# V and K projections in split precision: the third product in bf16 instead of float32r

**Profiler page.** One profiled execution on the slowest core, in us unless ns is written; L12 is line 12 of the kernel. 1 busy time (PEld: TensorE's weight loads), 2 busy tenths in 40 slices (PEclk: granted clock), 3 DMA queues, 4 the chain that ended last, 5 costly groups with the idle time before them and its releaser, 6 DMA issues.

```text
span 381.7 us, 7380 instructions; the slowest of 8 cores (378.7 to 381.7 us)
## 1 busy us (share of the span) xinstructions
PE 365.0 (96%) x2896; PEld 336.9 (88%) x2897; DVE 230.2 (60%) x461; ACT 185.2 (49%) x393; POOL 50.1 (13%) x113
## 2 busy tenths in 40 slices
PE   7899999999999999999999999999999999999991
PEld 6897787879999998878986999999999999989881
DVE  1659999976988854856545424154444444568773
ACT  3287544218456658486654211343333333656551
POOL 0033030000200000000000000202323232440111
PEclk9999999999999999999999999999999999999997
DMA  7998367306800004999997528988899889999801
GB/s 192 322 349 269 112 221 218 113 0 182 258 3 0 2 1 121 291 312 335 337 302 231 167 73 226 299 264 248 267 281 276 279 288 259 284 304 317 266 2 59
DMA packets 24993, 79.52 MB, mean 208 GB/s; under 512 B 4088, under 2 KB 5240, under 8 KB 24448
## 3 DMA queue, kind: packets, MB, share of 16 engines
q1 hardware_dynamic: 24816, 78.92, 66.3%
q10 hardware_dynamic: 144, 0.14, 0.1%
HBM read 77.43 MB, written 1.62 MB: 207 GB/s over the span
## 4 chain that ended last, share of the span: by engine, by line
PE 72%; DVE 14%; ACT 5%; DMA 4%; issue 3%; SPq 0%; POOL 0%; DVEq 0%; ACTq 0%
PE bank L1272 32%; PE bank L1326 12%; PE bank L1262 7%; DVE flo L1175 4%; PE bank L1506 2%; PE bank L1421 2%; PE bank L1412 2%; PE bank L1498 2%; PE bank L1400 2%; PE bank L1433 2%; DMA ring<-in_wstream 2%; DMA x<-in_x 2%; PE bank L1448 2%; PE bank L1380 1%; ACT fhi L866 1%
## 5 line engine op out<-in xcount | busy, mean ns | idle before, releaser
L1272 PE MATMUL bank<-xn,ring 128*128 128x140 f32 x656 | 78.3, 283 | 0.0
L1272 PEld LDWEIGHTS bank<-xn,ring 128*128 128x128 f32 x656 | 78.2, 190 | 0.0
L1272 PE MATMUL bank<-h,ring 128*128 128x140 f32 (+1 forms) x544 | 73.7, 293 | 1.2 <-issue 1.0
L1272 PEld LDWEIGHTS bank<-h,ring 128*128 128x128 f32 x544 | 70.8, 190 | 2.3 <-issue 1.8
L1212 DVE SCALAR_TENSOR_TENSOR cvt<-bank,prm,cvt 128x138 f32<-128x138 f32 x84 | 30.3, 360 | 40.5 <-ACT cvt L883 39.0
L1028 DVE SCALAR_TENSOR_TENSOR c_sb<-u_sb,prm,c_sb 128x170 f32<-128x170 f32 x120 | 39.1, 389 | 0.0
L1175 DVE TENSOR_TENSOR flo<-ring,fhi 128x1024 bf16<-128x1024 f32 x22 | 25.9, 1220 | 9.6 <-ACT fhi L866 9.6
L1326 PE MATMUL bank<-hhi,whi 128*128 128x384 f32 (+1 forms) x96 | 31.5, 328 | 0.0
L1326 PE MATMUL bank<-hhi,wlo 128*128 128x384 f32 (+1 forms) x96 | 31.3, 326 | 0.0
L1326 PE MATMUL bank<-hlo,whi 128*128 128x384 f32 (+1 forms) x96 | 31.3, 326 | 0.0
L1506 PE MATMUL bank<-gparts,fhi 128*128 128x276 f32 x176 | 29.8, 304 | 1.4 <-POOL gparts L612 0.9
(11 more groups left out here) (182 smaller groups left out, 572.0 us busy)
## 6 DMA issues: line engine op xcount, KB each, us to landing
ring<-in_wstream SPq DMA_DIRECT2D x117, 512.0 KB, 6.1
xst<-in_xw SPq DMA_DIRECT2D x8, 512.0 KB, 4.0
ck<-in_ck SPq DMA_DIRECT2D x4, 1024.0 KB, 11.0
cv<-in_cv SPq DMA_DIRECT2D x4, 1024.0 KB, 12.2
x<-in_x SPq DMA_DIRECT2D x2, 400.0 KB, 5.7
prm<-in_prm SPq DMA_DIRECT2D x1, 767.5 KB, 9.9
x<-in_x SPq DMA_DIRECT2D x1, 560.0 KB, 10.1
ring<-in_wstream SPq DMA_DIRECT2D x2, 256.0 KB, 6.5
```

The source lines that it names most:

```text
L1272: mm = pe.matmul(out_of(name)[:, at:at + n], chunk(c, k), x[:, k, :], start=(k == 0), stop=(k == KT - 1))
```

**Old kernel.**

| What | Value |
|---|---|
| time, median of 3 runs | 384.02 us (384.01 to 385.15) |
| the profiled execution's own time | 383.52 us |
| its span on the slowest core | 381.7 us |
| TensorE matmul busy | 365.0 us (96%) |
| VectorE busy | 230.2 us (60%) |
| ACT busy | 185.2 us (49%) |
| POOL busy | 50.1 us (13%) |
| V jobs of tiles 0 to 7 | 36.6 to 83.4 us |
| Q jobs, to the first K matmul | 83.4 to 92.7 us |
| K jobs | 92.7 to 144.4 us |
| granted TensorE clock in these stages | 1.00 |

**Computes.**

```python
h = rmsnorm(x, norm1_g)                     # 1024 prompt tokens + 64 sample tokens, D = 1024
proj = h @ w_in + b_in                      # float32
q, k, v, glu_a, glu_b, g_attn, g_conv = jnp.split(proj, SPLITS, axis=-1)   # k and v: 512 columns each
k = rmsnorm(k.reshape(b, t, N_HEADS, HEAD_DIM), k_norm_g)
v = v.reshape(b, t, N_HEADS, HEAD_DIM)
# then: stick-breaking attention over k and v, a convolution branch, gates, and a ConvFFN
```

**Modification.**

`wlo`, the low part of the weights, is written in bf16, and POOL makes a bf16 copy of the high part of each token tile (`hfirst` for tiles 0 to 5, `hlast` for the rest, which lies where the token preparation had its buffers). The product of high tokens and low weights uses these two. For each pair of k-tiles a job now has four float32r matmuls and then two in bf16. The number of matmuls and their columns stay the same. V waits for a tile's copy ahead of its first bf16 matmul, and K for all nine copies.

```diff
--- before.py
+++ after.py
@@ -49,6 +49,8 @@
 KGROUPS = [(0, 384), (384, 768), (768, TW)]
 
 WARM_UP = 14
+
+HB = 6 * P
 
 NSLOT = 8
 W_FRONT, W_Q, W_K, W_GATE, W_CONV, W_ATTN, W_OUT, W_UP, W_DOWN = np.cumsum(
@@ -301,6 +303,7 @@
         krk = place("krk", [P, 2, 384], zone=zb)
         ksq_parts = place("ksq_parts", [P, 2, 2, 384], F32R, zone=zb)
         bonesr = place("bonesr", [P, P], F32R, zone=zb)
+        hlast = place("hlast", [P, KT, TW - HB], BF16, zone=zb)
         zc = [at_a]
         wT = place("wT", [P, 4, KT, P], zone=zc)
         x140 = place("x140", [P, KT, CN], zone=zc)
@@ -310,7 +313,8 @@
         hhi = place("hhi", [P, KT, TW], F32R, zone=zk)
         hlo = place("hlo", [P, KT, TW], F32R, zone=zk)
         whi = place("whi", [P, 4, KT * P], F32R, zone=zk)
-        wlo = place("wlo", [P, 4, KT * P], F32R, zone=zk)
+        wlo = place("wlo", [P, 4, KT * P], BF16, zone=zk)
+        hfirst = place("hfirst", [P, KT, HB], BF16, zone=zk)
         ze = [at_k]
         ck = place("ck", [P, PAIRS, PAST], zone=ze)
         cv = place("cv", [P, PAST // P, AW], zone=ze)
@@ -360,6 +364,7 @@
         quarter_done, half_done, hs_done = sem("quarter_done"), sem("half_done"), sem("hs_done")
         sq_done, ssum_done, sd_done, rs_done = sem("sq_done"), sem("ssum_done"), sem("sd_done"), sem("rs_done")
         h_done, hhi_done, hlo_done, own_done = sem("h_done"), sem("hhi_done"), sem("hlo_done"), sem("own_done")
+        hb_done = sem("hb_done")
         init_done, const_done, v_done = sem("init_done"), sem("const_done"), sem("v_done")
         sig_glu, sig_masked, u_glu, u_done, tap_done = sem("sig_glu"), sem("sig_masked"), sem("u_glu"), sem("u_done"), sem("tap_done")
         ksq_hi, ksq_lo, ksq_done, ksd_done, krk_done, qk_done = sem("ksq_hi"), sem("ksq_lo"), sem("ksq_done"), sem("ksd_done"), sem("krk_done"), sem("qk_done")
@@ -405,6 +410,10 @@
 
         def cols_of(t):
             return P if t < NT - 1 else DEC
+
+        def bf16_of(c0, c1):
+
+            return hfirst[:, :, c0:c1] if c1 <= HB else hlast[:, :, c0 - HB:c1 - HB]
 
         def chunk(c, tile=0, n=P):
             return ring[:, c % NSLOT, P * tile:P * tile + n]
@@ -553,19 +562,32 @@
                 pool.tensor_tensor(sig[:, m, :], sig[:, m, :], par("uvalid", 0, UN), ALU.mult).then_inc(sig_masked, 1)
                 if m:
                     glu_state(pool, m - 1)
+            def bf16_copy(t):
+
+                c0, c1 = P * t, P * t + cols_of(t)
+                pool.wait_ge(hhi_done, turn_of(t) + 1)
+                if t == HB // P:
+                    ready(pool, f"stat{SAMPLE - 1}")
+                pool.tensor_copy(bf16_of(c0, c1), hhi[:, :, c0:c1].bitcast(F32)).then_inc(hb_done, 1)
+
+            bf16_copy(0)
             glu_state(pool, CT - 1)
-
+            for t in range(1, 4):
+                bf16_copy(t)
 
             pool.wait_ge(hlo_done, 5)
             pool.wait_ge(h200_done, 2)
             pool.tensor_copy(h140[:, :, 0:S0], h200[:, :, UH - HALO:US]).then_inc(own_done, 1)
             pool.tensor_copy(h140[:, :, S0:CN], h200[:, :, UN - QS:UN]).then_inc(own_done, 1)
+            bf16_copy(4)
             pool.wait_ge(prm_in, 16)
             pool.tensor_copy(identb[:, :], par("ident", 0, P)).then_inc(const_done, 1)
             pool.wait_ge(mask_in, 16)
             pool.tensor_copy(causalb[:, :], maskf[:, 0:P]).then_inc(const_done, 1)
             pool.tensor_copy(smaskb[:, :], maskf[:, P:P + DEC]).then_inc(const_done, 1)
             pool.tensor_copy(hmaskb[:, :], maskf[:, P + DEC:]).then_inc(const_done, 1)
+            for t in range(5, NT):
+                bf16_copy(t)
 
             pool.wait_ge(hlo_done, NT)
             pool.tensor_copy(bonesr[:, :], par("bones", 0, P)).then_inc(const_done, 1)
@@ -1258,9 +1280,15 @@
                     if t == 0 and k % 2 == 0:
                         pe.wait_ge(split_lo, k // 2 + 1)
                     cols = slice(AW * (k % 2), AW * (k % 2) + AW)
-                    for i, (x, w) in enumerate(((hhi, whi), (hhi, wlo), (hlo, whi))):
-                        mm = pe.matmul(out_of(f"v{t}"), x[:, k, tok], w[:, k // 2, cols],
-                                       start=(k == 0 and i == 0), stop=(k == KT - 1 and i == 2))
+                    for i, x in enumerate((hhi, hlo)):
+                        pe.matmul(out_of(f"v{t}"), x[:, k, tok], whi[:, k // 2, cols], start=(k == 0 and i == 0), stop=False)
+                    if k % 2 == 0:
+                        continue
+                    if k == 1:
+                        pe.wait_ge(hb_done, t + 1)
+                    for kk in (k - 1, k):
+                        mm = pe.matmul(out_of(f"v{t}"), bf16_of(P * t, P * t + P)[:, kk, :],
+                                       wlo[:, k // 2, AW * (kk % 2):AW * (kk % 2) + AW], start=False, stop=(kk == KT - 1))
                 done(mm, f"v{t}")
 
             def project(name, c, x, n, at=0, made=None):
@@ -1322,9 +1350,17 @@
                     if j == 0 and k % 2 == 0:
                         pe.wait_ge(split_lo, len(C_V) + k // 2 + 1)
                     at = AW * (k % 2) + P * m
-                    for i, (w, x) in enumerate(((whi, hhi), (whi, hlo), (wlo, hhi))):
-                        mm = pe.matmul(out_of(f"k{j}")[:, 0:c1 - c0], w[:, k // 2, at:at + P], x[:, k, c0:c1],
-                                       start=(k == 0 and i == 0), stop=(k == KT - 1 and i == 2))
+                    for i, x in enumerate((hhi, hlo)):
+                        pe.matmul(out_of(f"k{j}")[:, 0:c1 - c0], whi[:, k // 2, at:at + P], x[:, k, c0:c1],
+                                  start=(k == 0 and i == 0), stop=False)
+                    if k % 2 == 0:
+                        continue
+                    if j == 0 and k == 1:
+                        pe.wait_ge(hb_done, NT)
+                    for kk in (k - 1, k):
+                        at = AW * (kk % 2) + P * m
+                        mm = pe.matmul(out_of(f"k{j}")[:, 0:c1 - c0], wlo[:, k // 2, at:at + P], bf16_of(c0, c1)[:, kk, :],
+                                       start=False, stop=(kk == KT - 1))
                 done(mm, f"k{j}")
 
             def head_sums(j):
```

**Estimate beforehand.** VectorE was taken to bound V early, TensorE V from 70 us and all of K. Savings of 1.0 us in K and 0.3 in V, less 0.3 for POOL's copies, gave -1.0 us: 383.0 us, between 381.6 and 384.8 us.

**After the run.** Change in run time: +1.2%.

The changed kernel took 389.48 us (median of 4 runs, 388.76 to 390.25), the kernel before 384.58 us beside it: a ratio of 1.0125, with a 95% interval of 1.0102 to 1.0147. It is 4.9 us slower. The profiled execution took 388.76 us, with a span of 386.8 us on its slowest core.

The account below looks back on a forecast made before the run.

Parts of the forecast that it names:

- 1.0 saved in K: K projection, where matmuls fill TensorE: 96 matmuls turned bf16 save about 10 ns each, 1.0 us, all on the path.
- 0.3 in V: V projection: bf16 could give 0.6 us, but only the later half, bound by TensorE, counts, so 0.3 us saved.
- 0.3 lost to POOL's copies: Token preparation in V: POOL copies beside VectorE slow it where it sets the pace, costing 0.3 us in all.
- three or four copies fall where VectorE sets the pace; I put 0.1 us on it for each: Earlier part of V, before 70 us: of nine POOL copies, only these cost time, 0.3 us in all.
- the longer tensor-tensor operations: VectorE in token preparation: expected to suffer less beside a POOL copy than two taps, which took 1.38 against 0.64 us.
- The step on where the copies fall: Token preparation: each POOL copy, about 1.2 us, starts with the VectorE subtraction that the job waits for anyway.
- The saving of 10 ns on each matmul: V and K matmuls: bf16 saves 5 to 13 ns each, about 10, estimated from fixed costs and the down projection.
- The other side: V: copies hold VectorE 0.7 us each, TensorE waits for copies; about 3 us lost, 1.3 gained, 385.7 us; slower: 0.13.
- no wait of TensorE for a copy: V jobs: each copy is needed four matmuls later, so TensorE should not wait for it.
- no halving of the matmul time by the type: V and K: matmul cost barely depends on type; bf16 saves about 10 ns of 229 or 174 ns.
- VectorE setting the pace early in V: V before 70 us: VectorE is the limit, busy 5.25 of 5.40 us between 36.6 and 42.0 us, TensorE 5.04.
- the work behind K just moves along: After the K projection: what follows waits for K and shifts with it.

**Why the prediction was wrong.**

The prediction said 383.0 us, a gain of 1.0 us: 1.0 saved in K, 0.3 in V, and 0.3 lost to POOL's copies. Measured was a loss of 4.9 us, from 384.58 to 389.48 us. K saved 0.2 us, V lost 4.7 us, and the work behind K took 0.4 us more, which is within what that part varies by between kernels that don't differ in it.

- **The main cause of the outcome is that POOL's copies block VectorE.** Each of the copies of tiles 0 to 5 stops one VectorE addition until the copy is over and makes it 0.7 to 0.9 us longer. The means of the three additions that sum a tile's squares grew from 704, 426 and 292 ns to 889, 703 and 419 ns, 4.7 us over eight tiles. TensorE then waits for the sums. The kernel before with only these copies added, used by nothing, took 388.75 us against 383.73 us. The change without the copies took 383.84 us, and with the copies made by ACT 383.47 us.
- **The step that failed: "three or four copies fall where VectorE sets the pace; I put 0.1 us on it for each".** Both factors were wrong. The size was 0.7 to 0.9 us: the trace of the kernel before had shown two taps of the convolution at 1.38 us beside a POOL copy and at 0.64 us without one, and the prediction set this aside for "the longer tensor-tensor operations". What counts is the length of the copy, not that of the operation it stops. And six copies counted, not three or four: between 60 and 70 us, where TensorE had set the pace, VectorE was almost as full (9.20 of 10.00 us, with waits of 0.2 and 0.3 us for a tile). One stall of 0.76 us for a tile is more than that, and VectorE set the pace for two more tiles: TensorE was busy there for 8.56 of 10.00 us.
- **The step on where the copies fall also failed.** They were thought to run beside the subtraction that follows the rounding. But VectorE does the sums of a coming tile first and the subtraction afterwards (addition at 41.93 us, subtraction at 43.02 us, with the copy from 41.92 to 42.96 us), so each copy met an addition on the way to TensorE's next sum. The order of VectorE's instructions in the code said so.
- **The saving of 10 ns on each matmul was right for a matmul, and wrong for this order of them.** With the copies left out and the eight bf16 matmuls of a job set in one block behind its 16 of float32r, one took 218 ns for 512 columns and 164 ns for 384, against 228 and 174 ns in float32r. In pairs between float32r matmuls, as in the change, the gain is mostly gone: 0.2 us in K instead of the predicted 1.0, and nothing in V instead of 0.3. The prediction had taken its price from the down projection, where eight stand together.
- **The other side was named, with the right mechanism, but the chance of a slower kernel was put at 0.13.** It said that copies which hold VectorE up by 0.7 us each and make TensorE wait would give 385.7 us. The hold-up was of that size. V lost 4.7 us and not 3, since six tiles paid it, with no wait of TensorE for a copy, and hardly anything was gained against it.
- What was right: no halving of the matmul time by the type, VectorE setting the pace early in V, no wait of TensorE for a copy, and that the work behind K just moves along.

**What to carry to other kernels.**

Before work is put on POOL beside a busy VectorE, look at which VectorE operations start while it runs: here additions of two SBUF operands that began beside a copy of about 1 us were held until it was over, whatever their own length, and two taps that read one tile were too. "POOL is 13% busy" says nothing about that. ACT made the same copies here for nothing, in a gap where it waited anyway. The cheaper type of matmul paid where eight of it stood together, and not in pairs, and moving matmuls about can also move the small ones that other engines wait for.

**What the runs showed that was not expected.**

- Between float32r and bf16 matmuls each pair of changes cost some 18 ns (384 columns) to 30 ns (512 columns), as much as two or three bf16 matmuls save.
- POOL is held up as well. In the kernel after, two POOL copies of 1024 and 512 elements took 2.76 us together, because the first was released at 80.11 us, just behind a subtraction of VectorE that began at 80.08 us and took 1.23 us; alone a copy of 1024 elements takes 1.04 us, and one of 512 took 0.61 us in the kernel before.
